# A high half moved ahead of the root, another ahead of an activation, and two turnings swapped, in a two-layer trunk

## What was changed

In `ffn_scalar`, the high half of the sixth chunk (c0+5) is made behind the first SiLU and ahead of the first `act_step`, where it was made behind the second SiLU. In the stages' loop of ScalarE, in FFNs 1 to 3, the high half of the fifth chunk (c0+4) is made ahead of the root, where it was made behind it. In attention, TensorE turns the probabilities of group 1 ahead of the queries of group 3, where it did the opposite; ScalarE's own order in attention (`copy_q(3)`, then `copy_probs(1)`) stays.

```diff
             gate_step(0)
+            next_split((c0 + 2, 0))
             act_step(0)
...
             gate_step(1)
-            next_split((c0 + 2, 0))
             with act_e.Fori(0, NG - 2) as i:
...
             values(0)
+            turn_probs(1)
             turn_q(3)
-            turn_probs(1)
             turn_o(0)
             scores(3)
...
+                early = kind == "ffn" and n > 0
+                if early:
+                    split_hi(act_e, (c + 4, 0))
                 norm_rstd(act_e, n)
-                split_hi(act_e, (c + 4, 0))
+                if not early:
+                    split_hi(act_e, (c + 4, 0))
                 load_table(ACT.Silu)
```

## The computation

```python
for li in range(2):
    x = x + 0.5 * swiglu(rmsnorm(x, ffn1_norm[li]), ffn1_w_gate[li], ffn1_w_up[li], ffn1_w_down[li])
    h = rmsnorm(x, mix_norm[li])
    x = x + (hybrid_gdn_shortconv(h, ...) if li % 2 == 0 else sliding_window_attention(h, ...))
    x = x + 0.5 * swiglu(rmsnorm(x, ffn2_norm[li]), ffn2_w_gate[li], ffn2_w_up[li], ffn2_w_down[li])
return rmsnorm(x, final_norm)

def swiglu(x, w_gate, w_up, w_down):      # w_gate, w_up 1024 x 2816, w_down 2816 x 1024
    return (jax.nn.silu(x @ w_gate) * (x @ w_up)) @ w_down
```

## Where the time went without the edit

| what | before |
|---|---|
| median of 3 runs | 996.03 us (995.19 to 999.85) |
| profiled execution, its own time | 996.98 us |
| span of the profiled execution | 995.0 us |
| TensorE busy | 978.2 us (98%) |
| VectorE busy | 622.2 us (63%) |
| ScalarE busy | 475.8 us (48%) |
| GpSimd busy | 78.4 us (8%) |
| granted clock of TensorE, mean | 0.998 |

### Profiler output for the unedited kernel

One profiled execution on the slowest core, in us unless ns is written; L12 is line 12 of the kernel. 1 busy time (PEld: TensorE's weight loads), 2 busy tenths in 40 slices (PEclk: granted clock), 3 DMA queues, 4 the chain that ended last, 5 costly groups with the idle time before them and its releaser, 6 DMA issues.

```text
span 995.0 us, 19436 instructions
## 1 busy us (share of the span) xinstructions
PE 978.2 (98%) x8172; PEld 959.3 (96%) x8172; DVE 622.2 (63%) x619; ACT 475.8 (48%) x527; POOL 78.4 (8%) x76
## 2 busy tenths in 40 slices
PE   8999999999999999999999999999999999999997
PEld 8999999999999999999999999999999998999996
DVE  6755555799955566555557655555789486555554
ACT  7644444656543454343436534343647365343443
POOL 0100101000000011010100110101002101000000
PEclk9999999999999999999999999999999999999999
DMA  9665656453433356656555565566551254656551
GB/s 293 223 230 183 206 174 211 130 172 122 135 120 96 117 170 214 209 174 206 183 197 170 177 203 186 194 195 216 165 174 48 81 184 158 225 191 193 190 190 42
DMA packets 136309, 172.84 MB, mean 174 GB/s; under 512 B 4309, under 2 KB 123850, under 8 KB 136266
## 3 DMA queue, kind: packets, MB, share of 16 engines
q1 hardware_dynamic: 135792, 171.63, 53.4%
q10 hardware_dynamic: 474, 0.58, 0.2%
HBM read 171.15 MB, written 1.05 MB: 173 GB/s over the span
## 4 chain that ended last, share of the span: by engine, by line
PE 90%; DVE 4%; ACT 2%; issue 2%; DMA 1%; POOL 0%; SPq 0%; POOLq 0%; ACTq 0%; DVEq 0%
PE bank L363 24%; PE bank L368 24%; PE bank L364 24%; PE bank L714 6%; PE bank L1525 3%; DVE w_lo L334 1%; DMA raw<-in_ffn_w_up 1%; ACT w_hi L322 1%; PE bank L954 1%; PE bank L941 1%; PE bank L1585 1%; DVE var L528 1%; PE bank L930 0%; POOL silu_r L691 0%; PE bank L1601 0%
## 5 line engine op out<-in xcount | busy, mean ns | idle before, releaser
L334 DVE TENSOR_TENSOR w_lo<-raw,w_hi 128x2048 fp32r<-128x2048 f32 x152 | 349.8, 2301 | 188.1 <-ACT w_hi L322 188.0
L363 PE MATMUL bank<-h_hi_rest,w_hi 128*128 128x256 f32 x1428 | 393.7, 278 | 0.7 <-DVE h_lo_rest L486 0.6
L364 PE MATMUL bank<-h_lo_rest,w_hi 128*128 128x256 f32 x1428 | 392.4, 277 | 0.0
L368 PE MATMUL bank<-h_hi_rest,w_lo 128*128 128x256 f32 x1428 | 385.0, 277 | 0.0
L322 ACT ACTIVATE w_hi<-raw 128x2048 fp32r<-128x2048 f32 x159 | 302.8, 1908 | 140.3 <-PE bank L368 138.5
L363 PEld LDWEIGHTS bank<-h_hi_rest,w_hi 128*128 128x128 f32 x1428 | 268.2, 188 | 1.4 <-DVE h_lo_rest L486 0.8
L364 PEld LDWEIGHTS bank<-h_lo_rest,w_hi 128*128 128x128 f32 x1428 | 268.2, 188 | 0.0
L368 PEld LDWEIGHTS bank<-h_hi_rest,w_lo 128*128 128x128 f32 x1428 | 263.9, 188 | 0.0
L363 PE MATMUL bank<-act_hi,w_hi 128*128 128x256 f32 x480 | 133.6, 278 | 3.8 <-DVE w_lo L334 3.8
L364 PE MATMUL bank<-act_lo,w_hi 128*128 128x256 f32 x480 | 133.4, 278 | 0.0
L368 PE MATMUL bank<-act_hi,w_lo 128*128 128x256 f32 x480 | 133.3, 278 | 0.0
(11 more groups left out here) (285 smaller groups left out, 1240.7 us busy)
## 6 DMA issues: line engine op xcount, KB each, us to landing
raw<-in_ffn_w_up SPq DMA_DIRECT2D x44, 1024.0 KB, 5.3
raw<-in_ffn_w_down SPq DMA_DIRECT2D x44, 1024.0 KB, 4.9
raw<-in_ffn_w_gate SPq DMA_DIRECT2D x43, 1024.0 KB, 5.3
raw<-in_hyb_w_in SPq DMA_DIRECT2D x14, 1024.0 KB, 5.4
raw<-in_swa_w_qkv SPq DMA_DIRECT2D x6, 1024.0 KB, 5.1
raw<-in_hyb_w_out SPq DMA_DIRECT2D x4, 1024.0 KB, 5.3
raw<-in_swa_w_o SPq DMA_DIRECT2D x4, 1024.0 KB, 5.1
raw<-in_ffn_w_gate SPq DMA_DIRECT2D x2, 512.0 KB, 6.9
```

The costliest lines, as they stand in the source:

```text
L334: nc.vector.tensor_tensor(w_lo[slot(ch)][:], raw[:, slot(ch), :], w_hi[slot(ch)][:].bitcast(F32), ALU.subtract).then_inc(lo_split, 1)
L363: nc.tensor.matmul(out_ap, w_hi[s][:, wcols], mv_hi, start=start, stop=False, skip_group_check=True)
L364: i = nc.tensor.matmul(out_ap, w_hi[s][:, wcols], mv_lo, start=False, stop=False, skip_group_check=True)
L368: return nc.tensor.matmul(out_ap, w_lo[s][:, wcols], mv_hi, start=False, stop=stop, skip_group_check=True)
```

## A guess before measuring

The prediction took TensorE, busy 98% of the span, to bound the kernel. It summed 996.0 - 5.7 (three FFN waits) - 0.4 (pipeline restarts) + 0.5 (attention) = 990.4 us, range 988.5 to 993.0.

## On the chip

The kernel now needs 0.65% less time.

The kernel with the change took 990.34 us (median of 5 runs, 989.02 to 990.96), the kernel before 995.3 us in runs beside it (median of 5, 995.19 to 999.85). The ratio is 0.9935, with a 95% interval of 0.9918 to 0.9952: faster by about 0.65%, or 5.0 us.

What follows compares the result with a forecast made beforehand.

Steps and rivals of the forecast that it cites:

- The three waits of TensorE: Sixth chunk of FFNs 1, 2 and 3: waits of 1.9 us each vanish, 5.7 us, plus 0.1 to 0.2 each for restart.
- The times in FFN 1 of the first SiLU: ScalarE: first SiLU about 1.8 us earlier, near 362.7; sixth high half can start near 363.4 instead of 369.92.
- The reason given: FFNs: fifth chunk's 1.91 us move into idleness ahead of the root, SiLU comes earlier, sixth high half starts 6.5 us earlier.
- The loss in attention: Attention: ScalarE still copies queries 3 before probabilities 1, so the scores' wait of 0.7 us grows by about 0.5 us.
- The strongest way to the other side: FFNs: late fifth chunk delays root, SiLU gains nothing, waits stay or grow some 0.7 us each; about 998.6 us.

## Looking back

### Why the prediction was right

**The main cause.** ScalarE rounds each chunk of weights to a high half, VectorE then subtracts to get its low half, and TensorE needs both. The high half of an FFN's sixth chunk stood behind the second SiLU in ScalarE's program, so its low half came late, and TensorE stood for 1.9 us at that chunk in each of FFNs 1, 2 and 3. With that high half alone moved up, to behind the first SiLU, the kernel took 989.98 us against 997.04 us before (ratio 0.9919), and all three waits were gone from TensorE's list. With the other FFN move alone, the fifth high half ahead of the root, 0.9 us were left of each wait and the time was 992.21 us.

**The three waits of TensorE, priced at 5.7 us with 0.1 to 0.2 us each for the restart behind the gap.** Right in mechanism and nearly in size. The trace before shows 2.2 us lost in finished products at each gap, 0.1 us more than was allowed: 6.5 us together, where the sum had 6.1.

**The times in FFN 1 of the first SiLU (forecast 362.7 us) and of the sixth high half (363.4).** Right: they came at 362.37 and 362.89, in a trace that ran 0.35 us ahead.

**The reason given, that the fifth chunk's move makes the SiLU earlier and the sixth's high half follows it.** The order of importance was wrong. The prediction let the sixth high half gain 6.5 us by both moves together; the sixth's move by itself is enough, because ScalarE idled 2.25 us in front of the activation's high half, and 1.9 us of work fit there. The fifth's move adds lead that nothing uses: TensorE is without a wait at that chunk with 0.6 us of lead as well as with 1.6, and at the same mean clock of 0.997 the spans were 987.8 to 988.3 us with the sixth's move alone and 987.7 us with both FFN moves. Its gain was also smaller than the 1.8 us by which the SiLU came earlier: GpSimd's product behind the SiLU took 2.15 us instead of 1.36, because it now ran beside VectorE's low half, and so with that move alone 0.9 us of each wait stayed.

**The loss in attention, priced at 0.5 us for ScalarE's order, in which the queries' copy stands ahead of the probabilities'.** The wait of TensorE for the scores' inputs grew as forecast, from 0.74 to 1.23 us, but the loss in the trace is 0.72 us, and ScalarE's order is half of it: with its two copies swapped as well, in one execution, 0.38 us of loss remained. About 0.2 us of that was left out of the sum: moved up, the turning of the probabilities came to a bank that VectorE had not finished reading. VectorE's last read of the scores of group 2, for which the program makes that turning wait, ran from 755.57 to 756.25, and the turning began at 756.40; from the first product of the values (L1614) to the turning passed 2.84 us, and 2.62 before to the turning that stood there. With both FFN moves but without the swap the kernel took 988.48 us against 990.34 us with it, from runs on different occasions; its trace shows no loss in attention.

**The strongest way to the other side, the fifth chunk arriving late, so that the root queues behind its high half.** It did not come about. The high half waited for its load until 355.76 and was done 2.83 us before the root could start.

**What the prediction left out: the clock.** The sum took the clock as it was. In the profiled execution before, the granted clock fell to 0.50 for a little over 3 us behind the gap in FFN 2, which cost about 1.7 us; the profiled execution after held 1.000. It is not the main cause: at the same mean clock of 0.998 the spans before were 993.8, 994.5 and 995.1 us, and after 988.3 and 988.4 us for the whole change, so 5.4 to 6.8 us remain, which is what the gaps less attention give (6.5 - 0.7 = 5.8). Whether fewer gaps make such falls rarer is open. The mean clocks of eight runs before were 0.993 to 0.999, those of the kernel with the change 0.997 to 1.000. But of the three gaps in one trace only one had a fall behind it, and kernels without the gaps had falls elsewhere.

**How close the number came.** That 990.34 us lies 0.1 us from the 990.4 forecast is in part luck. The sum started from 996.0 us, and the kernel before took 995.3 in the runs beside; the drop was forecast at 5.6 us and measured at 5.0, while the gaps less attention give 5.8. The runs of one kernel lie further apart than these differences (995.19 to 999.85 us before).

### What to carry to other kernels

Where an engine waits for a conversion, look at where that conversion stands in the converting engine's program, and for the nearest idle time ahead of it that is as long; here a move into a wait that existed anyway delayed nothing, and that one move was enough. When an order is swapped on one engine, swap it in the engine that takes the results over, or the new first result waits behind the old one; here that took back half of the loss, and leaving the order as it was took back all of it. Before you count on a lead that one engine gains, check which engines now run side by side further down the chain: of 1.8 us gained ahead of the SiLU, 0.8 were lost again on the way to the activation.

### What the runs showed of the hardware

**GpSimd stands still beside VectorE's subtraction of two inputs.** The same product of 128 x 512 took GpSimd 1.3 us alone, and 2.15 to 2.6 us when it started while VectorE was making a low half of 128 x 2048. GpSimd after, in FFN 1:

```profile
363.06 2.16 POOL L691 TENSOR_TENSOR silu_r<-silu,work 128x512 f32<-128x512 f32 x1 [39.45 <-ACT silu L600]
368.74 2.60 POOL L691 TENSOR_TENSOR silu_r<-silu,work 128x512 f32<-128x512 f32 x1 [3.52 <-ACT silu L600]
```

VectorE's low halves of that trace ended at 364.07 and 370.19, and GpSimd's products at 365.22 and 371.34: 1.15 us later both times, whatever the overlap. VectorE's operation kept its 2.28 us. So GpSimd did next to nothing until VectorE was done, and its busy time of 86.1 us against 78.4 is waiting, not work: the same 44 products took 1.49 us each on average instead of 1.32, 7.7 us in all. The Trainium skill, page "SBUF — State Buffer", section "SBUF: two separate sides", says that the port pair shared by the two engines is an exclusive lock, which a VectorE operation with two SBUF inputs holds for the whole instruction against a GpSimd operation that reads SBUF, if it starts first. The trace agrees: VectorE started first both times, and GpSimd ended 1.15 us behind it. With the whole change it costs TensorE nothing, since the lead of 1.6 us is left; with the fifth's move alone it was the 0.8 us that kept half of the wait.

**The clock falls for some 3 us without any gap.** In the profile of the kernel with the sixth's move alone, TensorE's windows in the hybrid mixer show it:

```profile
298.00:299.00 1.00, 1.00 (x9) 1.00 (x9) 1.00 (x1) 0.00 (x0) 0.00 (x0) 0.86 0.00 0
299.00:300.00 1.00, 1.00 (x7) 1.00 (x6) 1.00 (x1) 0.00 (x0) 0.00 (x0) 0.50 0.00 0
300.00:302.00 2.00, 2.00 (x11) 2.00 (x11) 0.03 (x1) 0.00 (x0) 0.00 (x0) 0.50 0.29 79
302.00:304.00 2.00, 2.00 (x19) 2.00 (x19) 0.00 (x0) 0.00 (x0) 0.00 (x0) 0.97 1.08 378
```

What ran before were short products (128 x 128 weights with 1 column for 1.8 us, and ahead of that four with 128 columns and 16 of 64 x 64), and TensorE counted as busy throughout. Three of the six profiles have this fall, with either FFN move alone and with both without the swap; none of these edits touches the mixer, and the other three, the profile before among them, passed the same place at 1.00. What decides it stays open.
